# Attention in ten units of 128 rows instead of sixteen of 74, and the last modulation blocks summed in the projection

**Profile.** One profiled execution on the slowest core, in us unless ns is written; L12 is line 12 of the kernel. 1 busy time (PEld: TensorE's weight loads), 2 busy tenths in 40 slices (PEclk: granted clock), 3 DMA queues, 4 the chain that ended last, 5 costly groups with the idle time before them and its releaser, 6 DMA issues. The chain is left out here.

```text
span 495.6 us, 7714 instructions; the slowest of 8 cores (487.6 to 495.6 us)
## 1 busy us (share of the span) xinstructions
PE 461.7 (93%) x2881; PEld 392.1 (79%) x2881; DVE 356.8 (72%) x639; ACT 243.0 (49%) x416; POOL 54.4 (11%) x48
## 2 busy tenths in 40 slices
PE   0779899999999999999999989969899999999997
PEld 0214588888888998888778767659899999999997
DVE  2438798675888974670069986864677999999862
ACT  2546270533004764251133357764567777687740
POOL 0006151000000101221063100000000010111000
PEclk9987979999999999999999999997979999999999
DMA  7988829604465893423080136738958787778501
GB/s 222 332 263 294 237 104 260 229 0 171 132 209 169 263 332 128 127 91 124 0 190 1 41 95 174 202 113 274 334 222 292 248 289 244 271 261 274 231 1 50
DMA packets 26565, 92.87 MB, mean 187 GB/s; under 512 B 3220, under 2 KB 4116, under 8 KB 26016
## 3 DMA queue, kind: packets, MB, share of 16 engines
q1 hardware_dynamic: 25648, 90.41, 56.2%
q10 hardware_dynamic: 720, 1.45, 1.3%
q0 software_dynamic: 160, 0.52, 0.3%
HBM read 90.41 MB, written 1.96 MB: 186 GB/s over the span
## 5 line engine op out<-in xcount | busy, mean ns | idle before, releaser
L313 PE MATMUL fi_acc<-fi_h,late_high_slices 128*128 128x296 f32 x192 | 52.3, 356 | 2.0 <-DVE fi_h L1771 2.0
L858 DVE SCALAR_TENSOR_TENSOR pj_mod_acc<-raw_slices,keep_csilu,pj_mod_acc 128x512 f32<-128x512 f32 x56 | 42.6, 761 | 11.4 <-DMA raw_slices<-in_stream 5.5
L310 PE MATMUL fi_acc<-fi_h,late_low_slices 128*128 128x148 f32 x192 | 44.5, 240 | 0.0
L275 DVE TENSOR_TENSOR low_slices<-raw_slices,high_slices 128x512 fp32r<-128x512 f32 x53 | 35.1, 707 | 7.6 <-ACT high_slices L269 7.3
L313 PEld LDWEIGHTS fi_acc<-fi_h,late_high_slices 128*128 128x128 f32 x192 | 37.7, 197 | 2.1 <-DVE fi_h L1771 2.1
L269 ACT ACTIVATE high_slices<-raw_slices 128x512 fp32r<-128x512 f32 x58 | 34.6, 628 | 8.0 <-PE pj_unit L313 4.0
L310 PEld LDWEIGHTS fi_acc<-fi_h,late_low_slices 128*128 128x128 f32 x192 | 37.9, 200 | 0.0
L304 DVE TENSOR_TENSOR late_low_slices<-raw_slices,late_high_slices 128x1024 fp32r<-128x1024 f32 x25 | 30.2, 1221 | 8.6 <-ACT late_high_slices L297 8.1
L1579 POOL TENSOR_TENSOR fi_g<-fi_gx,fi_g 128x296 fp32r<-128x296 f32 x11 | 11.6, 1055 | 175.3 <-ACT fi_g L1708 175.3
L313 PE MATMUL fi_acc<-fi_g,late_high_slices 128*128 128x296 f32 x120 | 30.3, 341 | 0.0
L297 ACT ACTIVATE late_high_slices<-raw_slices 128x1024 fp32r<-128x1024 f32 x25 | 26.0, 1052 | 8.1 <-DMA raw_slices<-in_stream 6.2
(11 more groups left out here) (315 smaller groups left out, 1306.8 us busy)
## 6 DMA issues: line engine op xcount, KB each, us to landing
raw_slices<-in_stream SPq DMA_DIRECT2D x116, 512.0 KB, 6.0
more_raw_slices<-in_stream SPq DMA_DIRECT2D x35, 512.0 KB, 6.3
tokens<-in_xT SPq DMA_DIRECT2D x4, 1024.0 KB, 12.6
mx_bias<-in_bias SPq DMA_DIRECT2D x16, 192.0 KB
fi_x<-in_x_own SPq DMA_DIRECT2D x1, 592.0 KB, 5.3
mx_state<-in_start SPq DMA_DIRECT2D x1, 516.0 KB, 5.7
out_new_state<-mx_state SPq DMA_DIRECT2D x1, 516.0 KB
out_new_v<-values SPq DMA_DIRECT2D x1, 512.0 KB
```

The source lines that it names most:

```text
L275: return eng.tensor_tensor(lo, self.raw_at(PLACE["w", i]), hi.bitcast(F32), ALU.subtract)
L310: low = lambda: pe.matmul(out[:, 0:n], a[1], b[:, 0, :], start=False, stop=False)
L313: mm = pe.matmul(out, a[0], b, start=first, stop=last)
L858: dve.scalar_tensor_tensor(out=to, in0=raw, scalar=csilu[:, k:k + 1], in1=to, op0=ALU.mult, op1=ALU.add).then_inc(w.mod_used, 1)
```

**Timings so far.**

- time, median of 3: 495.09 us
- profiled execution: span of its slowest core: 495.6 us (its cores: 487.6 to 495.6 us)
- busy: TensorE, VectorE, ScalarE, GpSimd: 93%, 72%, 49%, 11%
- `project` ends (last copy of values): 247.2 us
- attention's loop of units: about 290 to 332.3 us
- of it, one bias pass of VectorE (74x768): 0.95 us
- first product of the output projection: about 334.5 us
- VectorE idle before the first mLSTM weights (waits for a transfer): 24.72 us, to 250.28
- DMA: 92.87 MB, 187 GB/s over the span

**Reference program.**

```python
sh1, sc1, g1, sh2, sc2, g2 = jnp.split(jax.nn.silu(c) @ w_mod + b_mod, 6, -1)   # g2: blocks 10 and 11
h = rmsnorm(x, norm1_g) * (1 + sc1) + sh1
aq, ak, av, mq, mk, mv, mo, gt = jnp.split(h @ w_in, splits, -1)
s = q @ k.T * AD ** -0.5 + bias          # per head, window keys (bias -inf outside) and 128 context keys
o_att = softmax(s) @ v                   # 8 heads of 64
o = concat([o_att, rmsnorm(h_ml, ml_g) * sigmoid(mo)])
x = x + g1 * (o @ w_out)
h = rmsnorm(x, norm2_g) * (1 + sc2) + sh2
x = x + g2 * conv_ffn(h, w_up, conv_w, conv_b, w_down)
```

**Change tried.** The 148 query rows of a head are cut into 128 and 20. Eight units hold the first 128 rows of one head each; two units hold the last 20 rows of four heads each, at offsets of 32 partitions. The scores of two heads stand in the two halves of the array's rows, the values of two heads in the two halves of its columns, and the product with the values gives features by tokens directly, so that `finish` turns nothing. The inverse sums are spread over the partitions by a product of ones with a diagonal that GpSimd makes. Half of each unit's turned probabilities is copied by ScalarE, half by VectorE. Modulation blocks 10 and 11 are summed at the end of `project`; the stream's ring runs on to the first weights of the output projection.

```diff
 # project
+                if t == 2:
+                    mod_columns(10)
+            mod_columns(11)
 ...
+            mod_block(10)
+            mod_block(11)
+            mod_take(10)
+            mod_take(11)
 # mix, TensorE
+            def rest_scores(n):
+                pe.wait_ge(*((state_done, N) if n else (bc_read, N)))
+                out = score_bank(n)
+                for at in (slice(0, BLK), slice(BLK, KEYS)):
+                    for j in range(2):
+                        mm = pe.matmul(out[64 * j:64 * j + 64, at], rest_queries(keep)[:, 2 * n + j, :], kT[:, 2 * n + j, at], start=True, stop=True)
+                mm.then_inc(scored, 1)
+            def pair_scores(hp):
+                pe.wait_ge(biased, 2 * hp + 2)
+                if hp == 0:
+                    pe.wait_ge(nd_read, N)
+                for at in (slice(0, BLK), slice(BLK, KEYS)):
+                    for j in range(2):
+                        rows_at = slice(AD * j, AD * j + AD)
+                        mm = pe.matmul(score_bank(2 + j)[:, at], qT[rows_at, 0, hp, 0:P], kT[rows_at, hp, at], start=True, stop=True)
+                        if at.start:
+                            mm.then_inc(scored, 1)
+            def at_turn(n):
+                pe.wait_ge(expd, n + 1)
+                ...
+                for half in range(2):
+                    if n:
+                        pe.wait_ge((taken_first, taken_last)[half], n)
+                    for t in range(HALF_AT):
+                        at = (half * HALF_AT + t) * P
+                        mm = pe.transpose(one[half][:, t * P:(t + 1) * P], prob[n % 3][:, at:at + P], ident)
+                    mm.then_inc(turned_p, 1)
+            def at_scales(hp):
+                ...
+                for j in range(2):
+                    mm = pe.matmul(out_bank(hp)[AD * j:AD * j + AD, OWN:2 * OWN], ones[:, 0:AD], scales[:, j, :], start=True, stop=True)
+            def at_values(hp):
+                ...
                 for t in range(AT):
-                    mm = pe.matmul(one[2 + n % 2][0:QT, 0:AD], probT[n % 2][:, t, :], v_at[:, t, h * AD:(h + 1) * AD], start=(t == 0), stop=(t == AT - 1))
+                    for j in range(2):
+                        h = 2 * hp + j
+                        mm = pe.matmul(out[AD * j:AD * j + AD, 0:OWN], v_at[:, t, h * AD:(h + 1) * AD], probT[j][:, t, :], start=(t == 0), stop=(t == AT - 1))
 ...
-            for n in range(UNITS + 3):
-                ...
+            for s in range(STEPS + 2):
+                if 1 <= s < STEPS:
+                    pair_scores(s - 1)
+                if s >= 3:
+                    at_values(s - 3)
+                if 1 <= s <= STEPS:
+                    if s == 1:
+                        head_sums(0)
+                        head_sums(1)
+                    at_turn(2 * s - 2)
+                    at_turn(2 * s - 1)
+                if 2 <= s < HP + 2:
+                    at_scales(s - 2)
 # mix, ScalarE, per step
+                if s < STEPS:
+                    exps(2 * s)
+                    exps(2 * s + 1)
+                ...
+                    take_first(2 * s - 2)
+                    take_first(2 * s - 1)
+                ...
+                    high_out(s - 3)
+                ...
+                    take_scales(s - 2)
+                if s in LATE_STEPS:          # (1, 2, 3, 4, 5)
+                    w.late_act(act, [LATE_STEPS.index(s)])
 # mix, VectorE, per step
-                if n in MOD_AT:
-                    mod_slice(MOD_AT.index(n))
+                    add_bias(2 * s)
+                    add_bias(2 * s + 1)
+                ...
+                    scale_out(s - 3)
+                ...
+                    take_last(2 * s - 2)
+                    take_last(2 * s - 1)
+                if s < STEPS:
+                    invert(2 * s)
+                    invert(2 * s + 1)
+                ...
+                if s in LATE_STEPS:
+                    w.late_low(dve, [LATE_STEPS.index(s)])
 # finish
-            for half in range(2):
-                for hp in range(HP):
-                    mm = pe.transpose(turned_bank(half)[:, hp, :], keep["heads"][0:QT, half, hp * P:(hp + 1) * P], keep["mats"][0:QT, MATS["ident"]][:, 0:QT])
-                mm.then_inc(heads_turned, 1)
-            ...
-            for j in range(KT):
-                mm = pe.matmul(banks[1][:, 0, j:j + 1], keep["mod_acc"][j // 4][:, j % 4 * P:(j % 4 + 1) * P], keep["ones"][:, 0:1], start=True, stop=True)
-            mm.then_inc(g2_out, 1)
```

More of the change, by code:

```diff
@@ L1084, in mix @@
         kw = [sb(f"mx_kw{j}", [P, TT - 1, MD]) for j in range(2)]
-        bc = [sb(f"mx_bc{j}", [P, NR]) for j in range(3)]
+        spreads = sb("mx_bc", [P, 3 * NR])
+        bc = [spreads[:, j * NR:(j + 1) * NR] for j in range(3)]
         dm = [sb(f"mx_dm{j}", [P, 2, OWN]) for j in range(2)]
         pw = [sb(f"mx_pw{j}", [P, 2, OWN]) for j in range(2)]
-        qw = [sb(f"mx_qw{j}", [P, OWN]) for j in range(2)]
+        scales = sb("mx_qw", [P, 2, OWN])
+        qw = [scales[:, j, :] for j in range(2)]
         num = sb("mx_num", [P, 2, MH, OWN])
@@ L1093, in mix @@
         prob = [sb(f"mx_prob{j}", [P, KEYS]) for j in range(3)]
[L1094 to L1099, removed]
+        probT = [x[:, :, :].rearrange("p t n -> p (t n)")[:, 0:AT * OWN].rearrange("p (t n) -> p t n", t=AT) for x in kw]
+        rest = spreads[:, 0:AT * 8 * REST].rearrange("p (t n j q) -> p t n j q", t=AT, n=2, j=4)
+        o_att, spread_scales = dm
+        low = sb("mx_low", [P, TURNS])
+        total = sb("mx_total", [P, TURNS])
         big = [ctx.enter_context(nc.psum_tensor(f"mx_big{j}", [P, 2 * BLK], F32)) for j in range(2)]
@@ L1133, in mix @@
         inverted = sem("mx_inverted")
+        bias_set = sem("mx_bias_set")
         turned_p = sem("mx_turned_p")
-        taken = sem("mx_taken")
+        taken_first = sem("mx_taken_first")
+        taken_last = sem("mx_taken_last")
+        filled = sem("mx_filled")
+        scales_set = sem("mx_scales_set")
+        scales_out = sem("mx_scales_out")
+        scales_read = sem("mx_scales_read")
         summed = sem("mx_summed")
-        heads_taken = sem("mx_heads_taken")
+        o_done = sem("mx_o_done")
+        o_hi = sem("mx_o_hi")
+        o_lo = sem("mx_o_lo")
+        pool_link = sem("mx_pool_link")
         vec_link = sem("mx_vec_link")
@@ L1141, in mix @@
         N = 2 * MH
-        GATED = 9
-        MOD_AT = [*range(2, KT + 2), *range(GATED + 1, GATED + 1 + KT)]
-        PRE_TURNS = (11, 12, 13, 15, 17)
+        LATE_STEPS = (1, 2, 3, 4, 5)
         def row(n):
@@ L1152, in score_bank, with out_bank @@
         def score_bank(n):
-            return (singles if n == 1 else big[n % 2])[0:QT, 0:KEYS]
+            return (singles if n == 1 else big[n % 2])[:, 0:KEYS]
+        def out_bank(hp):
+            return one[2 + hp % 2]
         @block.sync
         def _(sp):
+            rows_of = io["bias"].rearrange("(h a) q k -> h (a q) k", a=2)
             def load_bias(n):
@@ L1160, in load_bias @@
                     sp.wait_ge(biased, n - 2)
-                for rows in (slice(0, QT // 16 * 16), slice(QT // 16 * 16, QT)):
-                    sp.dma_start(bias[n % 3][rows, :], io["bias"][n][rows, :]).then_inc(bias_in[n % 3], 16)
+                if n >= 2:
+                    sp.dma_start(bias[n % 3][:, :], rows_of[n - 2, 0:P, :]).then_inc(bias_in[n % 3], 16)
+                else:
+                    sp.wait_ge(bias_set, n + 1)
+                    for j in range(4):
+                        sp.dma_start(bias[n][32 * j:32 * j + REST, :], rows_of[4 * n + j, P:OWN, :]).then_inc(bias_in[n], 16)
             sp.dma_start(causal[:, :, :, :], io["causal"]).then_inc(causal_in, 16)
@@ L1170, in _ @@
             sp.dma_start(io["new_m"], keep["m_out"][:, :]).then_inc(outs, 16)
-            ahead = PLACE["m", MOD_BLOCKS - 2, 0] + R
-            w.load(sp, ahead // 2 * 2)
+            w.load(sp, PLACE["w", OUT_AT] + R)
             sp.wait_ge(state_done, N)
             sp.dma_start(io["new_state"], state[:, :, :, :]).then_inc(outs, 16)
[L1175 to L1179, removed]
+            for n in range(3, TURNS):
+                load_bias(n)
+                if n in (6, 8):
+                    w.load(sp, PLACE["w", OUT_AT] + R + n - 4)
+            w.load(sp, PLACE["w", OUT_AT] + R + S_MIX)
             sp.wait_ge(outs, 64)
@@ L1183, in _ @@
         def _(pool):
+            link = Links(pool, pool_link)
+            for n in range(2):
+                pool.memset(bias[n][:, :], 0.0).then_inc(bias_set, 1)
             for n in range(N):
@@ L1190, in _, with spread_scale, fill_rest, low_out @@
                                    w_cols[:, 0:TT - 1, r:r + 1].to_broadcast([P, TT - 1, MD]), ALU.mult).then_inc(kw_done, 1)
+            def spread_scale(h):
+                n, j = 2 + h, h % 4
+                pool.wait_ge(inverted, n + 1)
+                if h == 0:
+                    pool.wait_ge(nd_done, N)
```

(147 more changed lines are left out.)

86 lines of the change are left out of this document (29 added, 57 removed).

**Effect.** The edit cost 0.67% of the run time.

The changed kernel took 499.64 us (median of 5 runs, 498.79 to 501.13) against 495.75 us of the kernel before on the same chip (494.9 to 496.72): a ratio of 1.0067, 95% interval 1.0041 to 1.0093. It is slower by 0.7%, some 3.3 us by that ratio (the two medians lie 3.9 us apart), and lies outside the range that was forecast. The profiled execution has a span of 496.8 us on its slowest core.

The account below looks back on a forecast made before the run. The chain through ScalarE and VectorE was to bound the attention: four steps of about 8 us, two longer, and 4.5 us of tail. Output projection about 4 us earlier, 1 us back for the clock: 492.0 us, range 487.0 to 498.0.

Parts of the forecast that it names:

- TensorE paces the old attention and would need little more than half the time: Attention, 290 to 332 us: TensorE sets the pace before; after the change it needs about 22 us instead of 39.7.
- The chain through ScalarE and VectorE then sets a step of about 8 us: Changed attention: a step of two units takes about 8 us with hand-overs; four steps and the tail end near 329.
- 4 us less than before: End of the attention: the output projection was to start about 4 us earlier, the heads' turning (0.96 us) being gone.
- One microsecond for a lower clock: Attention: 1 us taken back from the gain, as TensorE now waits about 3 us per step.
- The strongest way to slower: Attention: halves run serially (about 3 us), low clock doubles turnings (3.5 us); projection 3 us later, near 498 us; slower 0.23.
- The modulation costs 0.3 us at the end of the projection: End of the projection: of the moved modulation slices only their last columns and the add show, some 0.3 us.

**Why the prediction was wrong.**

The main cause of the slower kernel is TensorE's clock. The new attention gives TensorE so little to do between its waits that the granted clock falls to its lower level again and again, and TensorE's products stand in the chain that now sets the pace. With useless products put into those waits, and the work itself unchanged, the clock stayed at 1.00 and the attention took 39.4 us on every core instead of a median of 46.4; the kernel went from 0.7% slower than before to 0.5% faster. That 7 us is about twice the net loss of 3.3. The low clock costs this much only because of where the products stand. With the same instructions in another order, the first turning of a step ahead of the values of an older pair, the median fell to 39.4 us as well, and one core whose mean clock stayed as low (0.78) took 42.2 us instead of 47.

Point by point:

- *TensorE paces the old attention and would need little more than half the time.* Right. Two halves of the array do overlap: the scores of a pair start 1.5 to 1.6 us before the next work at full clock, where one after the other they would take twice 1.30. Values of a pair took 1.7 us, 1.5 were forecast. The Trainium skill, "TensorEngine Tiling (Array Packing)", section "Theoretical Speedup", gives up to twice the rate for a dimension of at most 64; the trace agrees, with 1.5 us for what would be 2.6.
- *The chain through ScalarE and VectorE then sets a step of about 8 us.* Right for the step, as long as the clock is full: with the useless products in the waits a step took 8.21 us. The stage then took 39.4 us, and 4 us less than before would be 39.3. That it agrees so well is partly luck: with only the modulation moved, and the attention in its old form, the stage already took 41.3, so 2.0 of these 3.9 us are the modulation's, which the forecast had not counted, and the new form gives 1.9. The Trainium skill, "TensorEngine Tiling (Array Packing)", section "PSUM Bottleneck", says that after a fourfold speedup of TensorE the copies out of PSUM may become the bottleneck; here, at about twice the rate, it was the whole chain of 8.2 us, copies included.
- *One microsecond for a lower clock.* This is the step that failed. It was taken as a small correction, although the waits of about 3 us per step had been forecast and a row was at hand in which 3.09 us of idling went with a mean clock of 0.69 over 10 us. Priced from the runs it is 46.4 minus 39.4, 7.0 us, in the order that the kernel has. The price was off because TensorE was taken to be nearly off the path. It has time to spare, but its scores, values and turnings stand in each step of the chain: at the lower clock a pair's scores took 2.93 us instead of 1.56, and a bias pass waited 2.30 us behind them. Whether a faster engine ceases to matter has to be asked at the clock that its new, emptier timeline will be granted.
- *The strongest way to slower.* It named the low clock, but tied it to halves that do not overlap, and let it double only the turnings. The halves overlapped, so that term came to nothing, and the low clock came near to doubling scores and values too. That the attention came out 3.1 us longer, close to this rival's 3 us, is luck.
- *The modulation costs 0.3 us at the end of the projection.* Too small by 1.0 us. With only the modulation moved the mLSTM stage grew by 0.37 us on every core, which is the last block's columns; but the columns of block 10 stand earlier in the projection, where TensorE sets the pace, and its last stretch grew by 0.93 us (36.84 us instead of 35.91). That the move would on balance gain some 3 us was not forecast either. The old attention had waited for the stream, and the turning of the heads had begun behind a wait of 3.09 us; with the modulation moved alone the attention fell from 43.3 to 41.3 us and the output projection from 24.8 to 22.6. What makes up the latter was not taken apart.
- *Nothing for the fills of the bias tiles.* The forecast left them out. On GpSimd, ahead of the first weighted keys, they took 1.42 us; TensorE waited 1.08 us for the keys, and on one core of the changed kernel its clock was lower behind that wait, which went with another 4.4. On VectorE they took 1.15 us off the stage and 0.45% off the whole.

The Trainium skill, "TensorE: Matmul & The Clock Gate", Part 1, says that the low clock is the default and "activity releases the throttle", and in the same page of the Trainium skill the section "HAM oscillation — how this bites in real kernels" tells of a loop whose waits throttle TensorE again in every round. The trace agrees: the clock fell and rose among the steps (0.50 to 1.00 in stretches of 5 us), and stayed at 1.00 when the waits were filled.

Two things are open: the 0.7 us from the up projection to the end, and the 0.5 us by which the mLSTM stage stayed longer with the fills moved (42.91 against 42.39 us with only the modulation moved).

**What to carry to other kernels.**

When a change takes work off TensorE, look at what is left between its waits before you count the gain: a granted clock of 1.00 in the old profile belongs to the old, full timeline. If the new limit is a chain that passes through TensorE, price that chain at both levels of the clock, and put what the chain waits for first in TensorE's order; that alone gave as much here (39.4 us) as keeping the clock. A quick test for the clock is to put useless products into its waits, in a PSUM bank that no other engine reads at that moment. And split a change of two parts before judging it: one half of this one gained 0.6%, while the other lost more than that.

**What the runs showed of the hardware that was not expected.**

- In the changed kernel the clock fell behind waits of 2.3 to 3.0 us (mean 0.66 from 290 us, 0.50 from 305, 0.55 from 325 on the slowest core). Behind a single wait of 1.08 us, with a short stop of 0.5 us at a barrier ahead of it, it was low on some cores and not on others of the same execution: 14 matmuls then took 3.38 us instead of 1.83, and the stage 48.5 us instead of 44.06. With the fills moved and that wait gone, one core of eight still lost it for a while in one of two profiled kernels (44.6 instead of 42.9 us).
- More work can be less time. Twenty products of 256 columns, some 10 us of TensorE in all (2.00 us for four), took 1.2% off the kernel that they were added to.
- A low clock costs little where the chain does not wait for TensorE: in the other order one core ran a pair's scores in 2.93 us instead of 1.56 and still took 38.0 us for the attention, and with useless products added, at full clock, the cores took 37.9.
- Some stages repeat to 0.06 us over eight cores when the clock is full (39.38 to 39.44; 42.39 to 42.40), and spread by several microseconds when it is not. A spread alone does not prove a low clock, though: the old attention took 42.9 to 45.0 us at a mean clock of 1.00 on seven of the eight cores, and ScalarE waited for transfers in it.
